# A two-layer backbone on eight cores: MLP 0, V and K on scaled but un-normalised activations, V turned afterwards, first steps in another order

### Which function is being tuned?

```python
def rmsnorm(x, g):
    inv = lax.rsqrt(jnp.mean(xf * xf, axis=-1, keepdims=True) + RMS_EPS)
    return (xf * inv) * g
def modulate(h, shift, scale):
    return h * (1.0 + scale) + shift
...
for i in range(2):
    sh1, sc1, gt1, sh2, sc2, gt2 = ada_terms(c, ada_w[i], ada_b[i])        # silu(c) @ (1024 x 6144)
    csh1, csc1, cgt1, csh2, csc2, cgt2 = ada_terms(c_ctx, ada_w[i], ada_b[i])
    h  = modulate(rmsnorm(x, norm1_g[i]), sh1, sc1);  hc = the same for ctx
    y, yc = (short_conv_mixer if i == 0 else neighbourhood_attention_mixer)(h, hc, ...)
    x = x + gt1 * y
    x = x + gt2 * (square(relu(modulate(rmsnorm(x, norm2_g[i]), sh2, sc2) @ w1)) @ w2)
    # layer 0 updates ctx in the same way; layer 1 reads its keys and values only
return rmsnorm(x, final_g)
```

### What does the change do?

Since inv is the same for all channels of a token, it can be multiplied onto the result of a product instead of its operand. h_hi and h_lo for MLP 0, V and K now hold x * (1 + scale) * g, made from x as each residual is done (scaled_hi, scaled_lo), and two more columns hold the shift of the latent and of the context tokens (shift_columns), so that the product delivers W^T shift beside it. Each result is then multiplied by INV, with ones for the two columns (times_inverse, VectorE), and the shift result is added as a bias on ScalarE (in the relu, or in shifted). mean_squares and inverse_rows of norms 1 and 2 move in between the products that follow, and keep_busy is dropped there.

V is computed with the weights stationary and 442 columns moving, and is turned with 32 transposes afterwards (v_turn). h_q, the operand of Q, is built on GpSimd from x, scale, INV and shift. START_STEPS is reordered; terms(1) is moved ahead of all products; ada_per_unit and ADA_TILES spread the modulation products differently; low parts of the first units are made in another place, and the last conv step comes ahead of the split beside it.

```diff
-START_STEPS = [("hi", 0, (0,)), ("hi", 0, (1,)), ("terms", 1), ("lo", 0, (0,)), ("sums", 1), ("lo", 0, (1,)),
-               ("hi", 1, (0, 1)), ("terms", 2), ("lo", 1, (0, 1)), ("sums", 2), ("hi", 0, (2,)), ("hi", 1, (2,)),
-               ("lo", 0, (2,)), ("lo", 1, (2,)), ("hi", 2, (0, 1, 2)), ("terms", 3), ("lo", 2, (0, 1, 2)), ("sums", 3),
...
+START_STEPS = [("hi", 0, (0,)), ("hi", 0, (1,)), ("sums", 1), ("lo", 0, (0,)), ("terms", 2), ("hi", 1, (0, 1)), ("sums", 2),
+               ("lo", 1, (0,)), ("lo", 0, (1,)), ("lo", 1, (1,)), ("hi", 0, (2,)), ("hi", 1, (2,)), ("terms", 3),
+               ("hi", 2, (0, 1)), ("sums", 3), ("hi", 2, (2,)), ("lo", 2, (0, 1)), ("hi", 0, (3,)), ("hi", 1, (3,)),
...
-ADA_TILES = list(range(16, 96))
+ADA_TILES = list(range(16, 24)) + list(range(32, 40)) + list(range(24, 32)) + list(range(40, 96))
...
+    if u < FIRST or U_CONV_OUT - 3 <= u < U_CONV_OUT:
+        return 1 if u < U_CONV_OUT - 1 else 0
...
-        return 1 if u < U_CONV_OUT + 4 else 0
+        return (2, 2, 2, 1, 1, 1, 1, 0)[u - U_CONV_OUT]
...
-    if u < U_V - 3:
-        return 2 if u % 4 == 0 else 1
+    if u < U_V - KT:
+        return 2 if u % 3 == 0 else 1
...
+    ev += [("norm", 2)] + [("unit", u) for u in range(U_V, U_V + 4)]
+    for p in range(4):
+        ev += [("unit", U_V + 4 + p), ("v_turn", p)]
+    ev.append(("unit", U_Q))
+    for p in range(4, PAIRS):
+        ev += [("unit", U_Q + p - 3), ("v_turn", p)]
+    ev += [("q_sum", 0)] + [("unit", u) for u in range(U_Q + 5, U_K + 1)] + [("q_sum", 1)]
...
             pool.wait_ge(hl_done, 3 * KT)
...
+            pool.wait_ge(hq_done, 1)
+            pool.wait_ge(am_set, 2)
+            pool.tensor_tensor(HQ[:, :, :], XQ[:, :, :], free(AM[:, 2, 0, 0:1], [[1, KT], [0, NQ]]), ALU.mult).then_inc(hq_done, 1)
...
+                terms(1)
...
-                if n:
-                    claim(("inv", n))
-                    keep_busy(1, 7)
...
-                if n:
-                    keep_busy(2, 7)
...
-                if n:
-                    keep_busy(2, 6)
...
+            def norm_between(n, k, first):
+
+                if k == first:
+                    mean_squares(n)
+                elif k == 2 * first + 1:
+                    inverse_rows(n)
...
+                    if norm:
+                        norm_between(norm, k, 1)
...
-                    for t in range(TT):
-                        claim(("v", half, t))
+                    for c in range(4):
+                        claim(("v", 4 * half + c))
...
-                            mm = pe.matmul(bank(("v", half, t))[0:TW, :], h[:, k, t * TW:(t + 1) * TW], wide(split, u)[:, kk, :],
-                                           start=(k == 0 and pass_ == 0), stop=(k == KT - 1 and pass_ == 2))
+                        for c in range(4):
+                            mm = pe.matmul(bank(("v", 4 * half + c))[:, 0:TOK + 2], wide(split, u)[:, kk, c * P:(c + 1) * P],
+                                           h[:, k, 0:TOK + 2], start=(k == 0 and pass_ == 0), stop=(k == KT - 1 and pass_ == 2))
+                    if u == U_V:
+                        norm_between(2, k, 0)
...
+            def v_turn(p):
+                dst = claim(("v_turn", p))
+                pe.wait_ge(vt_done, p + 1)
+                for t in range(TT):
+                    mm = pe.transpose(dst[0:TW, t * P:(t + 1) * P], VT[:, p, t * TW:(t + 1) * TW], IDN)
+                mm.then_inc(v_mm, 1)
...
-                        narrow_units([u], HH, HL, TOK)
+                        narrow_units([u], HH, HL, TOK + 2)
...
-                    narrow_units([ev[1], ev[1] + 1], HH, HL, TOK, (hh_done, hl_done, KT))
+                    pe.wait_ge(cols_set, 2)
+                    narrow_units([ev[1], ev[1] + 1], HH, HL, TOK + 2, (hh_done, hl_done, KT), 1)
...
+                root(n, TW, TT)
+                act.wait_ge(inv_done, n + 1)
+                act.activation(INV[:, 0:TOK], bank(("inv", n))[:, 0:TOK], ACT.Copy).then_inc(act_free, 1)
+
+            def scaled_hi(n, k):
+
+                act.wait_ge(am_set, n)
+                for cond, (a, b) in enumerate(((0, LK), (LK, TOK))):
+                    ins = act.activation(HH[:, k, a:b], X[:, k, a:b], ACT.Copy, scale=AM[:, n, cond, k:k + 1])
+                ins.then_inc(hh_done, 1)
...
+                    act.wait_ge(*freed(("unit", u)))
...
-                    act.activation(RR[:, s % 2, :], bank(("unit", u))[:, 0:TOK], ACT.Relu).then_inc(act_free, 1)
-                    act.wait_ge(*freed(("unit", u)))
+                    for cond, (a, b) in enumerate(((0, LK), (LK, TOK))):
+                        ins = act.activation(RR[:, s % 2, a:b], RV[:, s % 2, a:b], ACT.Relu, bias=RV[:, s % 2, TOK + cond:TOK + cond + 1])
+                    ins.then_inc(relu_done, 1)
+                    act.wait_ge(relu_done, i * KT + s + 1)
...
+                    scaled_hi(2, s - KT)
...
+            def shifted(dst, src, done):
+
+                for cond, (a, b) in enumerate(((0, LK), (LK, TOK))):
+                    ins = act.activation(dst[:, a:b], src[:, a:b], ACT.Identity, bias=src[:, TOK + cond:TOK + cond + 1])
+                ins.then_inc(done, 1)
+
+            def v_copies(half):
+
+                for p in range(4 * half, 4 * half + 4):
+                    act.wait_ge(*freed(("v", p)))
+                    shifted(VT[:, p, :], RW[p % 2], vt_done)
...
-                    act.activation(KK[:, p, :], bank(("unit", u))[:, 0:TOK], ACT.Copy).then_inc(act_free, 1)
+                    act.wait_ge(*freed(("unit", u)))
+                    shifted(KK[:, p, :], RW[p % 2], k_done)
...
+                    if k < FIRST:
...
+            def scaled_lo(n, k):
+
+                dve.wait_ge(am_set, n)
+                dve.wait_ge(hh_done, n * KT + k + 1)
+                for cond, a, b in ((0, 0, LK), (1, LK, TOK)):
+                    ins = dve.scalar_tensor_tensor(HL[:, k, a:b], X[:, k, a:b], AM[:, n, cond, k:k + 1],
+                                                   HH[:, k, a:b].bitcast(F32), ALU.mult, ALU.subtract)
+                ins.then_inc(hl_done, 1)
...
+                dve.tensor_copy(HH[:, :, TOK:TOK + 2], src).then_inc(cols_set, 1)
+                dve.wait_ge(cols_set, 2 * n - 1)
+                dve.tensor_tensor(HL[:, :, TOK:TOK + 2], src, HH[:, :, TOK:TOK + 2].bitcast(F32), ALU.subtract).then_inc(cols_set, 1)
...
-                    dve.wait_ge(hh_done, n * KT + k + 1)
-                    for cond, a, b in parts:
-                        ins = dve.scalar_tensor_tensor(HL[:, k, a:b], T1[:, k % 2, a:b],
-                                                       ADA[:, layer, cond, shift + k:shift + k + 1],
-                                                       HH[:, k, a:b].bitcast(F32), ALU.add, ALU.subtract)
...
+                scaled_lo(n, KT - 4)
+                scaled_lo(n, KT - 3)
+                inverse(n, TW, TT)
+                scaled_lo(n, KT - 2)
+                scaled_lo(n, KT - 1)
+
+            def times_inverse(dst, src, n):
+
+                dve.wait_ge(*freed(("inv", n)))
+                dve.tensor_tensor(dst, src[:, 0:TOK + 2], INV[:, :], ALU.mult).then_inc(dve_free, 1)
...
-                dve.tensor_copy(VV[:, t, half * 512:(half + 1) * 512], bank(("v", half, t))[0:TW, :]).then_inc(dve_free, 1)
+                for p in range(4 * half, 4 * half + 4):
+                    if p >= 2:
+                        dve.wait_ge(vt_done, p - 1)
+                    times_inverse(RW[p % 2][:, :], bank(("v", p)), 2)
...
-                if u < U_CONV_OUT and u % 3 == 1:
+                if u < U_CONV_OUT and (u % 3 == 1 or u == U_CONV_OUT - 1):
...
-                if u + AHEAD > FIRST:
+                if U_MLP0 <= u < U_V and (u - U_MLP0) % (2 * KT) < KT:
+                    i, s = divmod(u - U_MLP0, 2 * KT)
+                    dve.wait_ge(units_done, u + 1)
+                    if i or s >= 2:
+                        dve.wait_ge(a_done, i * KT + s - 1)
+                    times_inverse(RV[:, s % 2, :], bank(("unit", u)), 1)
...
+                        dve.wait_ge(vt_done, PAIRS)
+                    times_inverse(RW[p % 2][:, :], bank(("unit", u)), 2)
+                if u < FIRST:
+                    split_lo(u + FIRST)
...
                     if s == 0:
-                        dve.wait_ge(ada_set, groups_done[0])
+                        scale_terms(1, 0, PC_N2, 32)
+                    if s == KT - 1:
+                        shift_columns(1)
                     if s:
                         add_square(1, s - 1, TOK)
                     residual(u, s, 16, (xk_in, 16))
+                    if s >= HALF:
+                        scaled_lo(1, s - HALF)
...
-                    if n == 1:
-                        add_square(1, KT - 1, TOK)
-                        scale_terms(1, 0, PC_N2, 32)
```

(6 more changed lines are left out.)

154 lines of the change are left out of this document (72 added, 82 removed), and 11 rows, old and new, of the table START_STEPS.

### What does the profiler show before the change?

The page is one execution under the profiler, slowest core; times in us unless marked ns, Lnnn a source line. Parts: engine busy times, 40 slices in busy tenths (PEclk is TensorE's granted clock), DMA queues, the critical chain, the costliest instruction groups (busy, mean ns, idle before and its releaser), DMA issues.

```text
span 738.3 us, 9657 instructions; the slowest of 8 cores (735.2 to 738.3 us)
## 1 busy us (share of the span) xinstructions
PE 710.2 (96%) x3658; PEld 584.2 (79%) x3658; DVE 448.8 (61%) x756; ACT 252.7 (34%) x398; POOL 102.7 (14%) x81
## 2 busy tenths in 40 slices
PE   9698999997999999999999999999999999999995
PEld 5477899996978999999999999999877698744332
DVE  4459999998759997567765776666581233330002
ACT  5233333323336532453235322543251333221111
POOL 0002434322002310121012100210020320000000
PEclk9699999998999999999999999999999999999998
DMA  8997558758513777465657898853229871399992
GB/s 249 320 329 249 192 185 255 253 187 263 168 58 87 231 225 229 143 202 168 204 193 216 249 275 239 226 196 115 86 60 315 285 251 58 102 327 341 308 343 103
DMA packets 42957, 156.60 MB, mean 212 GB/s; under 512 B 4768, under 2 KB 5152, under 8 KB 42784
## 3 DMA queue, kind: packets, MB, share of 16 engines
q1 hardware_dynamic: 42768, 155.24, 66.8%
q0 software_dynamic: 144, 0.75, 0.4%
HBM read 155.71 MB, written 0.26 MB: 211 GB/s over the span
## 4 chain that ended last, share of the span: by engine, by line
PE 73%; DVE 15%; issue 5%; DMA 5%; ACT 1%; SPq 1%; POOL 0%; DVEq 0%; ACTq 0%; POOLq 0%
PE ps L734 51%; PE ps L760 8%; DVE ada_products L1112 7%; PE ps L751 6%; DMA raw_w<-wts 2%; DMA ada_pe<-adas 2%; PE ps L647 2%; DVE w_lo L1098 2%; PE ps L766 2%; DVE conv_y L1243 1%; PE ps L622 1%; DVE normed L1203 1%; PE ps L834 1%; PE ps L818 1%; DVE h_lo L1212 1%
## 5 line engine op out<-in xcount | busy, mean ns | idle before, releaser
L734 PE MATMUL ps<-h_hi,w_hi 128*128 128x440 f32 (+1 forms) x480 | 174.4, 366 | 2.9 <-DVE w_lo L1098 2.5
L1098 DVE TENSOR_TENSOR w_lo<-raw_own,w_hi 128x1024 fp32r<-128x1024 f32 (+2 forms) x105 | 135.3, 1291 | 65.4 <-ACT w_hi L892 64.4
L734 PE MATMUL ps<-h_lo,w_hi 128*128 128x440 f32 (+1 forms) x480 | 174.1, 365 | 0.9 <-DVE h_lo L1212 0.3
L1112 DVE CUSTOM_DVE_ANT_0 ada_products<-ada_tiles,silu_rows 128x1024 f32<-128x1024 f32 x128 | 172.5, 1348 | 2.9 <-DVE ada_sums L1112 2.2
L734 PE MATMUL ps<-h_hi,w_lo 128*128 128x440 f32 (+1 forms) x480 | 173.6, 364 | 0.0
L892 ACT ACTIVATE w_hi<-raw_own 128x1024 fp32r<-128x1024 f32 x105 | 109.4, 1051 | 133.4 <-PE ps L734 127.9
L734 PE MATMUL ps<-g_hi,w_hi 128*128 128x440 f32 x320 | 117.1, 366 | 3.8 <-ACT g_hi L942 3.8
L734 PE MATMUL ps<-g_hi,w_lo 128*128 128x440 f32 x320 | 116.9, 365 | 0.0
L734 PE MATMUL ps<-g_lo,w_hi 128*128 128x440 f32 x320 | 116.5, 364 | 0.4 <-POOL g_lo L573 0.4
L734 PEld LDWEIGHTS ps<-h_hi,w_hi 128*128 128x128 f32 x480 | 90.2, 188 | 12.3 <-issue 5.5
L734 PEld LDWEIGHTS ps<-h_lo,w_hi 128*128 128x128 f32 x480 | 89.6, 188 | 9.6 <-DVE h_lo L1212 3.1
(11 more groups left out here) (179 smaller groups left out, 664.2 us busy)
## 6 DMA issues: line engine op xcount, KB each, us to landing
raw_own<-wts SPq DMA_DIRECT2D x120, 512.0 KB, 5.4
ada_tiles<-adas SPq DMA_DIRECT2D x80, 512.0 KB, 4.8
ada_pe<-adas SPq DMA_DIRECT2D x16, 512.0 KB, 18.3
raw_w<-wts SPq DMA_DIRECT2D x16, 512.0 KB, 18.2
raw_h<-wts SPq DMA_DIRECT2D x14, 512.0 KB, 15.9
raw_ada<-wts SPq DMA_DIRECT2D x12, 512.0 KB, 9.5
raw_g<-wts SPq DMA_DIRECT2D x9, 512.0 KB, 14.6
raw_x<-wts SPq DMA_DIRECT2D x9, 512.0 KB, 16.9
```

The costliest lines, as they stand in the source:

```text
L734: mm = pe.matmul(dst[:, 0:tok], narrow(split, u)[:, k, :], act_[:, k, 0:tok], start=(k == 0 and pass_ == 0), stop=(k == KT - 1 and pass_ = ...
L1098: dve.tensor_tensor(*lo_parts(u, split_columns(u), D)).then_inc(lo_done, 1)
L1112: dve.tensor_tensor_reduce(JUNK[:, :], AR[:, n % ADA_SLOTS, :], CB[:, cond, :], 1.0, 0.0, ALU.mult, ALU.add, ACC[:, cond, tile:tile + 1]). ...
```

### How fast was the old version?

| | |
|---|---|
| median of three runs | 740.27 us (740.01 to 741.57) |
| the profiled execution | 740.22 us |
| its span on the slowest core | 738.3 us (735.2 to 738.3 over the cores) |
| mean granted TensorE clock of the cores | 0.978 to 0.982 |
| TensorE busy | 710.2 us, 96% of the span |
| VectorE busy | 448.8 us, 61% |
| ScalarE busy | 252.7 us, 34% |
| GpSimd busy | 102.7 us, 14% |
| HBM read | 155.71 MB |

### Faster or slower?

Change in run time: -1.5%.

The changed kernel takes 729.16 us, median of four runs (728.62 to 729.91), against 740.34 us for the kernel before on the same chip: a ratio of 0.985, 95% interval 0.983 to 0.986. Forecast were 728.3 us. Repeated later beside other kernels it took 729.1 (0.984, interval 0.983 to 0.986).

The account below looks back on a forecast made before the run. TensorE's time up to K was taken as the bound, the tail moving with it. Stage terms from start to Q summed to -11.9 us, from the profiled 740.2 (median 740.3) to 728.3 us; own range 724 to 732, wider 717 to 736.

Parts of the forecast that it names:

- Start, -3.2: From start to first product of unit 4: reordered first steps let it begin at 61.0, 3.2 us earlier; bounds 0 and 5.
- nearer the second: Unit 4's start was put at 61.0, between 63.2 (clock returns as late as now) and 59.6 (some 7 us earlier).
- Rival (b): At the start: the first steps give nothing, weight landing and VectorE's turns set the pace; 731.5 us, chance 0.17.
- Unit 5, -2.1: First conv units: fewer modulation products ahead of VectorE's splits remove the 2.1 us wait for unit 5's low half.
- Conv end -6.8: Between conv and conv-out: the wait for the last conv tile and the half clock behind it go, 6.8 us less.
- norm 1 -6.2: Conv-out to MLP 0: early h_hi and h_lo, with sums and inverse rows between products, save 6.2 of 9.1 us lost.
- Unit 40, +8.3: After units 32 to 39: VectorE's inverse multiplication makes g_hi and g_lo late; wait plus half clock cost 8.3 us.
- Rival (a): Unit 40 does not wait, as VectorE's work may be stretched less by GpSimd; 720.0 us, chance 0.22.
- (d): Slower: unit 40's wait comes at all four w1 chunks, VectorE needing over 4.8 us per unit; 752.3 us, chance 0.05.
- The side term for later chunks, +0.9: Three later w1 chunks: the chain behind the last unit grows, g_lo lands slightly late, 0.3 us each, +0.9.
- Two more columns, +0.9: Two shift columns more in 40 units of 24 products, 0.9 ns each: +0.9 us.
- Norm 2 and V, -9.6 with turns and Q wait +5.9: Norm 2 idle time -3.6, V at 442 columns -6.0, 32 transposes +3.5, q_sum 0 waiting for turn 6's bank +2.4.

### Why was the prediction right, and where it was not?

**The bound.** TensorE's time up to K decides, and what is gained there arrives: right. The stretch behind K differs by -0.6 us in the median over the cores (by +1.8 on core 1 alone, the slowest in both profiles).

**Start, -3.2.** Wrong in size: -1.15 over the cores, and -2.7 on core 1. Even the 1.15 is not sure: the other profiles with the same start put unit 4 at 61.6 to 62.5, which leaves 0.1 to 1.0. Two things failed. The step "55.01 - 51.09 = 3.92" and the late clock were read on one core, which was the latest of eight. And "nearer the second since the pauses are the point of the new order" did not ask whether VectorE keeps up: its first modulation product waits for a load inside the norm, which the terms of the sum did not contain. Rival (b), that the first steps give nothing, is true of this term; its 731.5 us did not come because other terms were better.

**Unit 5, -2.1.** The wait is gone, and units 4 to 23 gave 3.3. This too was read on one core: before, they took 102.0 us on core 1 and three others, and 103.2 or more on the four cores where the clock fell behind the wait. That fewer products ahead of the splits save time is shown by giving them back (+2.5); that they are what removed the wait at unit 5 is not, since with the products back the waits came at units 7, 8 and 10.

**Conv end -6.8 and norm 1 -6.2.** Together -13.1 against -13.0: right. Both are shown by undoing them: +7.6 at the conv end, +4.6 and +5.1 at the norms for the interleaving alone.

**Unit 40, +8.3.** Right in mechanism and size: pace 5.1 forecast and 5.12 measured, unit 39 6.9 us late forecast and 6.7 measured, +8.2 us in all. The prediction's own terms, 6.2 for the wait and 1.8 for the clock, add up to 8.0; the 8.3 is not derived. In the pace one part came otherwise: the splits take 1.22 us and not 1.73, the products 1.63 and not 1.39, so what GpSimd costs VectorE moved from the split to a product, and the sum of the unit stayed. Taking VectorE's work away from these units gives 7.7 back. Rival (a) is out, and so is (d): units 56, 72 and 88 begin without a wait. The side term for later chunks, +0.9, did not come; g_lo lands 3.9 us behind the start of the multiplication, not "4 to 4.8", and 4.6 are allowed.

**Two more columns, +0.9.** Mis-sized: a w1 chunk went from 38.29 to 38.72 us, 2.2 ns per product instead of 0.9 for the two columns, +2.1 in all with the K units. That this is near the two terms together (+1.8) is luck.

**Norm 2 and V, -9.6 with turns and Q wait +5.9.** From 518.39 to the first Q product at 561.34 pass 42.95 us on core 1; it was 51.12, so -8.2, where -3.6 - 6.0 and four of the turns give -7.9. V's products start 0.20 us apart instead of 0.23; this is read from the traces, no run undoes it. The wait ahead of q_sum 0 is 0.65 us and not 2.4:

```profile
567.97 0.65 PE L785 MATMUL ps<-consts,v_rows 128*110 128x128 f32 x4
569.27 1.10 PE L799 MATMUL ps<-consts,q_halves 128*128 128x64 f32 x8 [0.65 <-DVE v L1493]
```

The queue was the one named (VectorE's copy of turn 6 behind the low part of K 1), but VectorE's copy started at 568.53 and was done 7.9 us after Q began, not 9.2; and TensorE, which now switches between Q products and turns, came at 7.3 and not at 6.7.

So 728.3 against 729.16 is near for good reasons in the large terms, and by luck in the small ones: the start gave 2 us less than forecast, conv and norm 2 with Q gave 2.2 more. Over the cores the stretches gave 12.7 where 11.9 were forecast, but the time of the slowest core fell by 11.2 only, as its stretch behind K got longer.

### What carries over to other kernels?

Once a wait is removed, look at the next engine in the same stretch: VectorE was as long as TensorE over 28 units, and the gain at the start came through, in part, only when a GpSimd addition beside it was moved. When work must be put on an engine that is nearly full, move something else behind the deadline in the same edit; here four products placed some units later were worth 7.7 us. And read a start on every core before a difference there goes into a sum.
